# Gate chunks in three passes of rounded parts, and another order of the layer end

**Trace summary.** One profiled execution on the slowest core, in us unless ns is written; L12 is line 12 of the kernel. 1 busy time (PEld: TensorE's weight loads), 2 busy tenths in 40 slices (PEclk: granted clock), 3 DMA queues, 4 the chain that ended last, 5 costly groups with the idle time before them and its releaser, 6 DMA issues.

```text
span 339.1 us, 7009 instructions
## 1 busy us (share of the span) xinstructions
PE 319.1 (94%) x2854; PEld 270.5 (80%) x2854; DVE 219.0 (65%) x493; ACT 96.5 (28%) x202; POOL 41.8 (12%) x81
## 2 busy tenths in 40 slices
PE   3999998999999999889999999999999999969991
PEld 3788887878888898679988888877888889757990
DVE  3488599956435894886759546664742679458544
ACT  5252201151320101563316400133312011165321
POOL 3004850006000002320000000002400000220000
PEclk9699999999999999999999999999999999999997
DMA  7988732232452614999825553232445270794503
GB/s 277 285 292 284 266 95 93 94 95 96 130 124 85 196 59 120 288 171 307 290 67 178 177 201 123 82 105 81 112 119 164 74 198 2 224 274 109 166 3 128
DMA packets 43601, 52.83 MB, mean 156 GB/s; under 512 B 21040, under 2 KB 22640, under 8 KB 43568
## 3 DMA queue, kind: packets, MB, share of 16 engines
q1 hardware_dynamic: 40400, 45.71, 43.9%
q0 software_dynamic: 1728, 6.29, 7.7%
q10 hardware_dynamic: 1440, 0.37, 0.5%
HBM read 47.31 MB, written 4.72 MB: 153 GB/s over the span
## 4 chain that ended last, share of the span: by engine, by line
PE 75%; DVE 9%; DMA 7%; ACT 4%; SPq 2%; issue 1%; POOL 0%; ACTq 0%; DVEq 0%
PE pr L568 45%; PE pr L859 10%; PE pr L589 3%; PE wk L698 2%; DMA w_hi<-in_w_out 2%; DMA u<-y_rows 2%; SPq L443 2%; DVE att L1421 1%; PE wk L713 1%; PE wk L702 1%; DMA parm<-in_par 1%; PE wk L651 1%; DVE ss L1476 1%; PE wk L626 1%; PE wk L638 1%
## 5 line engine op out<-in xcount | busy, mean ns | idle before, releaser
L568 PE MATMUL pr<-h,wring 128*128 128x264 f32 x736 | 171.6, 389 | 0.0
L568 PEld LDWEIGHTS pr<-h,wring 128*128 128x128 f32 x736 | 137.2, 190 | 25.0 <-issue 1.5
L859 PE MATMUL pr<-a_hi,w_hi 128*128 128x264 f32 x96 | 27.6, 288 | 0.0
L859 PE MATMUL pr<-a_lo,w_hi 128*128 128x264 f32 x96 | 27.2, 283 | 0.0
L859 PE MATMUL pr<-a_hi,w_lo 128*128 128x264 f32 x96 | 27.2, 283 | 0.0
L1048 ACT ACTIVATE zs<-pr 128x264 f32<-128x264 f32 x16 | 6.2, 389 | 54.9 <-PE pr L568 52.1
L961 ACT ACTIVATE h<-x 128x264 f32<-128x264 f32 x24 | 9.5, 420 | 32.7 <-DVE x L1579 30.6
L1421 DVE COPY_PREDICATED att<-masks,wk 128x512 f32<-128x512 int32 x20 | 17.7, 952 | 1.0
L859 PEld LDWEIGHTS pr<-a_lo,w_hi 128*128 128x128 f32 x96 | 18.1, 188 | 0.1
L859 PEld LDWEIGHTS pr<-a_hi,w_hi 128*128 128x128 f32 x96 | 18.1, 188 | 0.1
L977 ACT ACTIVATE v<-pr 128x264 f32<-128x264 f32 x12 | 4.7, 389 | 47.3 <-PE pr L568 47.3
(11 more groups left out here) (283 smaller groups left out, 496.9 us busy)
## 6 DMA issues: line engine op xcount, KB each, us to landing
wring<-in_w_in SPq DMA_DIRECT2D x100, 256.0 KB, 3.3
wring<-in_w_out SPq DMA_DIRECT2D x20, 256.0 KB, 3.7
w_hi<-in_w_out POOLq DMA_DIRECT2D x6, 512.0 KB, 5.8
w_lo<-in_w_out POOLq DMA_DIRECT2D x6, 512.0 KB, 7.5
x<-in_xt SPq DMA_DIRECT2D x2, 528.0 KB, 4.7
out_y<-h SPq DMA_DIRECT2D x4, 264.0 KB, 2.1
ss<-in_hg_in SPq DMA_DIRECT2D x2, 512.0 KB, 4.0
qm<-sample_values SPq DMA_DIRECT2D x8, 128.0 KB, 3.5
```

The costliest lines, as they stand in the source:

```text
L568: mm = nc.tensor.matmul(ring_bank(layer, i)[:, 0:TT], wring[:, slot, n, :], act_in[:, k, :], start=(k == 0), stop=(k == KT - 1))
L859: mm = nc.tensor.matmul(ring_bank(layer, i)[:, 0:TT], w[:, j % WSLOTS, n, :], a[:, k, :], start=(k == 0 and p == 0), stop=(k == KT - 1 and ...
```

**Timings so far.**

| what | value |
|---|---|
| time, median of 3 runs | 340.9 us (338.95 to 342.48) |
| the profiled execution, its span | 339.1 us |
| TensorE busy | 319.1 us (94%) |
| VectorE busy | 219.0 us (65%) |
| ScalarE busy | 96.5 us (28%) |
| GpSimd busy | 41.8 us (12%) |
| chain that ended last, by engine | PE 75%, DVE 9%, DMA 7%, ACT 4% |
| chain, by line | L568 (plain chunks) 45%, L859 (three passes) 10% |

**Reference program.**

```python
def mixer_layer(x, pos, ...):
    h = rmsnorm(x, p['norm_w'])
    proj = jnp.einsum('bld,dn->bln', h, p['w_in']).astype(f32)
    (s5_u, s5_z, hg_q, hg_f, hg_i, hg_z, gla_q, gla_k, gla_v, gla_lr, gla_z,
     ret_q, ret_k, ret_v, ret_z) = jnp.split(proj, offs, axis=-1)
    ...
    y = jax.nn.gelu(y.reshape(bn, l, BRANCH))      # S5
    y = y * jax.nn.sigmoid(jnp.einsum('blc,cn->bln', y, w_glu.astype(jnp.float32)))
    ...
    mix = jnp.concatenate([y_s5 * jax.nn.silu(s5_z), y_hg * jax.nn.silu(hg_z),
                           y_gla * jax.nn.silu(gla_z), y_ret * jax.nn.silu(ret_z)], axis=-1)
    out = jnp.einsum('bln,nd->bld', mix, p['w_out'].astype(f32))
    return x + out.astype(x.dtype), (s5_re, s5_im, hg_new, gla_new, ret_new)
```

**Patch.** The 8 gate chunks of a layer are computed as `project_gate`: three matmuls per tile of weights instead of one. ScalarE writes the rounded weights (`g_hi`) and the rounded operand (`x_hi`), GpSimd subtracts to get the low parts of the weights, in place in the ring, and VectorE the low part of the operand, in place of h. The first gate chunk of a layer takes its products with `x_lo` last. The product of the retention scores moves ahead of the first gate chunk. At the layer end the GLU product comes after the head norms, VectorE mixes the six head tiles before the two S5 tiles, and the two plain output products take tiles 2 to 7 first, both of them, and then tiles 0 and 1. ScalarE does the GLU's tanh after the norms, with two more switches of its function table. Of GpSimd's three loads of w_hi the second and third wait until y has come back in rows. The diff, cut (semaphores, the waits of ring slots and `split_used` are left out):

```diff
 FIRST = 2
 SUM_AT = (5, 3)
+MIX_ORDER = (2, 3, 4, 5, 6, 7, 0, 1)
 BL = 32
 NB = TP // BL
...
             return nc.alloc_sbuf_tensor_at(name, [P, *shape], F32R, offset=nc.lookup_mls(first).memorylocations[0].addr)
+        g_hi = [over(f"g_hi{n}", q3, 3, KH, P)[:, n, :, :] for n in range(3)]
+        g_own = sb("g_own", KH, P, dt=F32R)
+        g_hi.append(g_own[:, :, :])
+        g_hi += [over(f"g_hi{n + 4}", k3, 2, KH, P)[:, n, :, :] for n in range(2)]
+        g_lo = over("g_lo", wring, RING, KH, P)
+        x_hi = sb("x_hi", KT, TT, dt=F32R)
+        x_lo = over("x_lo", h, KT, TT)
         w_hi = over("w_hi", qh, WSLOTS, KH, P)
         w_lo = over("w_lo", gates, WSLOTS, KH, P)
...
             return ring_use(layer, j) % RING
+        def gate_slot(layer, j):
+            return (layer * 2 * RCH + 2 * NP + j) % RING
...
         def part_ready(eng, n, k):
-            eng.wait_ge(mix_ready if n % 2 else h_ready, n // 2 * KT + k + 1)
+            if n % 2:
+                eng.wait_ge(mix_ready, n // 2 * KT + MIX_ORDER.index(k) + 1)
+            else:
+                eng.wait_ge(h_ready, n // 2 * KT + k + 1)
         def ring_bank(layer, i):
...
                         if operand is not None:
                             part_ready(pe, operand, k)
-                        mm = nc.tensor.matmul(ring_bank(layer, i)[:, 0:TT], wring[:, slot, n, :], act_in[:, k, :],
+                        mm = nc.tensor.matmul(ring_bank(layer, i)[:, 0:TT], wring[:, slot, n, :], h[:, k, :],
                                               start=(k == 0), stop=(k == KT - 1))
                     mm.then_inc(done if half else half_done, 1)
...
+            def project_gate(layer, i):
...
+                ring_free(pe, layer, i)
+                j = 2 * (i - NP)
+                use[0] += 2
+                bank = ring_bank(layer, i)[:, 0:TT]
+                late = i == NP
+                if late:
+                    pe.wait_ge(xhi_ready, layer + 1)
+                for half in range(2):
+                    pe.wait_ge(glo_ready, layer * 2 * NZ + j + half + 1)
+                    slot = gate_slot(layer, j + half)
+                    for n in range(KH):
+                        k = KH * half + n
+                        nc.tensor.matmul(bank, g_hi[(j + half) % GSLOTS][:, n, :], x_hi[:, k, :], start=(k == 0), stop=False)
+                        nc.tensor.matmul(bank, g_lo[:, slot, n, :], x_hi[:, k, :], start=False, stop=False)
+                        if not late:
+                            mm = nc.tensor.matmul(bank, g_hi[(j + half) % GSLOTS][:, n, :], x_lo[:, k, :], start=False, stop=(k == KT - 1))
+                    if not late:
+                        mm.then_inc(proj_done if half else half_done, 1)
+                if late:
+                    pe.wait_ge(xlo_ready, layer + 1)
+                    for k in range(KT):
+                        half, n = divmod(k, KH)
+                        mm = nc.tensor.matmul(bank, g_hi[(j + half) % GSLOTS][:, n, :], x_lo[:, k, :], start=False, stop=(k == KT - 1))
+                        if n == KH - 1:
+                            mm.then_inc(proj_done if half else half_done, 1)
             def mean_square(n):
...
                         .then_inc(var_done, 1)
+            def project_out_plain(layer):
...
+                slots = []
+                for j in range(2 * PLAIN):
+                    slots.append((use[0] % RING, 16 * (use[0] // RING + 1)))
+                    use[0] += 1
+                for tiles in (MIX_ORDER[0:6], MIX_ORDER[6:8]):
+                    for m in range(PLAIN):
+                        i = NCH + 8 + m
+                        if tiles[0] == MIX_ORDER[0]:
+                            ring_free(pe, layer, i)
+                            for slot, count in slots[2 * m:2 * m + 2]:
+                                pe.wait_ge(w_in_sem[slot], count)
+                        for k in tiles:
+                            if m == 0:
+                                part_ready(pe, 2 * layer + 1, k)
+                            mm = nc.tensor.matmul(ring_bank(layer, i)[:, 0:TT], wring[:, slots[2 * m + k // KH][0], k % KH, :],
+                                                  zs[:, k, :], start=(k == MIX_ORDER[0]), stop=(k == MIX_ORDER[-1]))
+                        mm.then_inc(out_done if k == MIX_ORDER[-1] else half_done, 1)
...
             def project_out(layer, m):
-                if m < PLAIN:
-                    product(layer, NCH + 8 + m, out_done, 2 * layer + 1 if m == 0 else None)
-                    return
                 i = NCH + 8 + m
                 ring_free(pe, layer, i)
-                for half in range(2):
+                for half in ((1, 0) if m == PLAIN else (0, 1)):
                     j = 2 * (m - PLAIN) + half
+                    first = half == (1 if m == PLAIN else 0)
                     if m < PLAIN + BY_DMA:
                         pe.wait_ge(lo_in[m - PLAIN], 16 * (layer + 1))
...
                         pe.wait_ge(wlo_ready, layer * 2 * SPLIT + j - 2 * BY_DMA + 1)
                     if m == PLAIN:
-                        pe.wait_ge(alo_ready, layer * 2 + half + 1)
+                        pe.wait_ge(alo_ready, layer * 2 + 2 - half)
                     for n in range(KH):
                         k = KH * half + n
                         for p, (w, a) in enumerate(((w_hi, a_hi), (w_hi, a_lo), (w_lo, a_hi))):
                             mm = nc.tensor.matmul(ring_bank(layer, i)[:, 0:TT], w[:, j % WSLOTS, n, :], a[:, k, :],
-                                                  start=(k == 0 and p == 0), stop=(k == KT - 1 and p == 2))
-                    mm.then_inc(out_done if half else half_done, 1)
+                                                  start=(first and n == 0 and p == 0), stop=(not first and n == KH - 1 and p == 2))
+                    mm.then_inc(half_done if first else out_done, 1)
             pe.wait_ge(zero_ready, 1)
...
                         pe.wait_ge(rqm_ready, layer + 1)
                         turn(layer, 5, [kd[:, P * b:P * b + P] for b in range(2)])
-                    if i == NP:
                         ret_scores(layer)
                     if i == NP + 1:
...
                 sample_outputs(layer, 0)
                 sample_outputs(layer, 1)
-                project(layer, NCH - 1)
-                glu_gate(layer)
+                project_gate(layer, NCH - 1)
                 ret_means(layer)
                 head_norms(layer)
-                for m in range(KT):
+                glu_gate(layer)
+                project_out_plain(layer)
+                for m in range(PLAIN, KT):
                     project_out(layer, m)
             mean_square(DEPTH)
...
             def high_operand(layer):
-                for half in range(2):
-                    act.wait_ge(mix_ready, layer * KT + KH * half + KH)
+                for half in (1, 0):
+                    act.wait_ge(mix_ready, layer * KT + (6 if half else KT))
                     part = slice(KH * half, KH * half + KH)
                     step(fn(a_hi[:, part, :], zs[:, part, :], ACT.Copy), ahi_ready)
...
+            def input_high(layer):
+                act.wait_ge(h_ready, (layer + 1) * KT)
+                if layer:
+                    act.wait_ge(proj_done, layer * NCH)
+                step(fn(x_hi[:, :, :], h[:, :, :], ACT.Copy), xhi_ready)
...
+            def gate_high(layer, j):
...
+                slot = gate_slot(layer, j)
+                act.wait_ge(w_in_sem[slot], 16 * ((layer * 2 * RCH + 2 * NP + j) // RING + 1))
+                if j < GSLOTS:
+                    if j == 0:
+                        act.wait_ge(s3_ready, layer + 1)
+                        act.wait_ge(q4_ready, layer + 1)
+                elif j % 2 == 0:
+                    act.wait_ge(half_done, layer * (NCH + KT) + NP + (j - GSLOTS) // 2 + 1)
+                else:
+                    act.wait_ge(proj_done, layer * NCH + NP + (j - GSLOTS) // 2 + 1)
+                step(fn(g_hi[j % GSLOTS], wring[:, slot, :, :], ACT.Copy), ghi_ready)
             def norm(n):
...
                 head_queries(layer)
                 evac(layer, C_RV0, v[:, 4, :])
+                input_high(layer)
                 evac(layer, C_RV1, v[:, 5, :])
                 s5_in_rows(layer, C_U0, 0)
                 use_silu()
                 turned(layer, 4, vt[:, :, 4:6, :])
+                gate_high(layer, 0)
+                gate_high(layer, 1)
                 s5_in_rows(layer, C_U1, 1)
                 turned(layer, 5, krt[:, :, :])
+                for j in range(2, GSLOTS):
+                    gate_high(layer, j)
                 for i in range(NP, NCH):
                     if i == NCH - 2:
...
                         act.wait_ge(yb_ready, layer + 1)
                         y_to_rows(act, layer, 1)
-                    if i == NCH - 1:
-                        negated_high(layer)
+                    j = 2 * (i - NP) + GSLOTS
```

(50 more changed lines are left out.)

**Outcome.** New time over old: 1.039, so slower.

The changed kernel took 353.45 us (352.6 to 356.33, 5 runs) against 340.85 us before in the same runs: ratio 1.039, 95% interval 1.034 to 1.044, so it is slower by 12.6 us. The forecast was 327 us. The traces are of single executions, the changed kernel's of one of 356.33 us.

A forecast was written before the change was run, and what follows sets the result against it. TensorE was taken to set the pace through the chunks, with a chain around it at the layer end. Terms 7.2 + 3 + 5 + 2.5 - 3.5, about 14 us off 340.9, gave 327 us, range 320 to 335.

The forecast's parts named there:

- Three-pass chunks cost 0.73 us less each: 16 gate chunks move from 3.63 us plain f32 to 2.90 us in three rounded passes: 11.6 us at most.
- GpSimd should keep up, at 1.04 us per low part: Gate chunks: two low parts per chunk on GpSimd take 2.1 us against TensorE's 2.90.
- Before the S5 outputs faster chunks only wait for VectorE, about 2.2 us per layer lost: Three faster chunks there wait for the DVE chain; some 3.6 us per layer of the 5.8 remain before the layer end.
- The layer end gives 7 us, net: Reordered layer ends: 3 us back in layer 0, 5 in layer 1, 2.5 for y's load, less 3.5 for waiting output products.
- the 3.5 us set aside for output products that wait for w_lo: Layer ends: two w_hi loads and their accumulating loads come later; 3.5 us charged over both layers for waiting output products.
- The way to the other side: GpSimd beside busy DVE takes 2.2 us per low part, 4.4 per chunk: 346 us; slower by over 1% had chance 0.04.

**Why the prediction was wrong.**

The prediction said 327 us, faster by 14; the kernel took 353.45 us against 340.85, slower by 12.6. The main cause is GpSimd's 32 subtractions of 128x512, which lengthen VectorE's operations on SBUF, so that TensorE waits for these and then runs at the lower clock. With each subtraction cut to one column, and the matmuls, waits and other engines' work kept, the changed kernel took 329.2 us, 24.3 less. Put beside the kernel with the new layer end and plain gate chunks, where nothing waits for them, they cost 6.3 us (336.4 to 342.7): there TensorE has 10.9 us of chunks to cover VectorE's chain instead of 8.9, nothing waits for `x_lo`, and the clock fell only in some executions. Between the profiled executions with whole and with cut subtractions lie 24.4 us: 14.8 are TensorE's waits for the S5 chain and `x_lo` (18.3 against 3.5), and some 10 the lower clock (an estimate: per layer 1.9 us behind `x_lo` and 2.3 in the S5 outputs, and 1.6 in one last gate chunk).

Stages of layer 1, from the traces' chains and timelines, in us ("sliver" is the changed kernel with one column per subtraction, "end alone" the new layer end with plain gate chunks):

| stage | before | changed | sliver | end alone |
|---|---|---|---|---|
| end of the last plain chunk ahead of the gate chunks to the S5 turns | 9.1 | 13.3 | 7.8 | 9.1 |
| S5 turns to the S5 outputs | 20.7 | 23.8 | 19.9 | 20.7 |
| S5 outputs and gated outputs | 8.5 | 10.9 | 8.6 | 8.5 |
| from there to the first output product in three passes | 28.3 | 25.9 | 25.9 | 25.6 |

Point by point:

- *Three-pass chunks cost 0.73 us less each.* Nearly right: the three between the S5 inputs and the S5 outputs took 8.9 us where they had taken 10.88, 0.66 each. The loss is not in the passes.
- *GpSimd should keep up, at 1.04 us per low part.* This is the step that failed. GpSimd did keep up (1.54 and 1.73 us per part in the mean, 1.27 to 1.28 with VectorE idle, and no wait of TensorE names it), but it was priced only against TensorE's demand, and what it does to VectorE stood nowhere in the sum. Of the S5 angle operations a TENSOR_SCALAR went from 0.43 to 1.38 us; a scan went from 1.22 to 2.20, and `x_lo` took 3.41 us where it took 2.35 with the subtractions cut. The Trainium skill has the rule, "SBUF — State Buffer", section "Who interferes with whom": a VectorE instruction with two SBUF inputs, or in a 2-port mode, and a GpSimd instruction that reads SBUF exclude each other for the whole instruction, and one with at most one SBUF input outside those modes does not. The trace agrees in kind: scans and subtractions that overlap take 2.2 us each, some 0.3 less than the sum of 1.2 and 1.27, and the operation with an input in PSUM stayed at 0.67 to 0.68 us beside a subtraction.
- *Before the S5 outputs faster chunks only wait for VectorE, about 2.2 us per layer lost.* The mechanism was right and with the sliver the wait is 1.7 us. In the changed kernel VectorE's chain is itself 3.9 us longer (10.7 to 14.6), and the wait 5.7.
- *No term for the operand's low part.* The forecast left out `x_lo` on VectorE. TensorE waited up to 3.6 us for it per layer. With one column of it the kernel took 345.7 us, 7.8 less. But with GpSimd's subtractions cut it costs nothing that the runs can tell: 329.2 us with it and 331.4 without, ratios to the kernel before of 0.968 and 0.966, each within 0.008. So this omission is part of the same cause.
- *No term for the clock.* TensorE ran at the lower level for 3.7 us behind the `x_lo` wait and 4.6 us behind the wait before the S5 outputs; these outputs took 10.9 us in place of 8.5. With the sliver and its wait of 1.7 us they took 8.6. The Trainium skill says in "TensorE: Matmul & The Clock Gate", section "What's actually happening", that a monitor sets the array's clock by how busy it has been recently; the trace agrees in so far as the level fell behind the long waits and not behind the short one.
- *The layer end gives 7 us, net.* Right in direction: alone it gave 4.6 us (341.0 to 336.4). From the end of the last gate chunk to the first product in three passes it took 15.8 and 13.4 us in layer 0, and 16.3 and 13.6 in layer 1, before and after: 2.4 and 2.7 back where 3 and 5 were expected, and 2.5 more for a shorter load of y. In the kernel before TensorE's waits in these stretches come to 2.3 and 3.0 us, in layer 1 2.5 of them for the load of y. The new order moves TensorE's work but takes none of it away, so little more than these waits could come back. Of the 3.5 us set aside for output products that wait for w_lo, 0.7 came. TensorE's wait for the load of y in the kernel before:

```profile
299.53 2.05 PE L820 MATMUL wk<-u,s5m_t 128*128 128x264 f32 x8 [2.53 <-DMA u<-y_rows]
```

- *The way to the other side was 346 us, by GpSimd too slow for TensorE at 2.2 us per part.* The engine was right, the mechanism was not. The parts took 1.5 to 1.7 us, fast enough; the harm went through VectorE, and was larger.

How the terms add up: the layer end alone gave 4.6 us, the three-pass chunks without GpSimd's work another 7.2 by the medians (336.4 to 329.2) and 4.0 by the spans of the profiled executions (334.0 to 330.0; the second was the longest of its four), where 7.2 had been forecast. The 329.2 us are close to the forecast of 327: what is wrong in the sum is mainly the missing term for GpSimd's work, which took 24.3. In layer 1 that is, changed kernel against sliver, 5.5 us up to the S5 turns (VectorE's angle operations and `x_lo` and the slow clock behind them), 3.9 to the S5 outputs and 2.3 in them, 11.7 in all; layer 0 has about the same.

One thing stays open. The last gate chunk of a layer runs its first 3.7 us at the lower clock (granted 0.54) in the changed kernel, where the same place had 1.00 in the kernel before. The chunk takes 4.7 us in place of 3.1, so it costs about 1.6 us each time. It came in all four such chunks traced with GpSimd's subtractions whole (with and without `x_lo`), and in one of the four traced with them cut; with plain chunks and the subtractions beside them it came in one of two, and without them in none of four. So it goes mostly with GpSimd's work, but can come without it. What decides it was not tested.

**What to carry to other kernels.**

GpSimd is not a free engine when VectorE is near the chain: before work is moved to it, list the VectorE operations that run beside it with both inputs in SBUF or as SBUF-to-SBUF copies and scalar operations, and add up to one GpSimd operation's length to each that overlaps (here 0.8 to 1.1 us beside subtractions of 1.27, and 0.5 on a copy). If one of these feeds TensorE, the price can also hold the lower clock behind the longer wait. Checking that the moved work is done in time answers only half of the question.

**What the runs showed of the hardware.**

- A small operation can wait for about the rest of the other engine's large one, in either direction. A VectorE subtraction of 8 elements per partition took 1.23 us behind a GpSimd operation, and 0.17 where GpSimd's subtractions were cut. In the run with one column per subtraction a GpSimd operation of 4 elements took 1.80 us beside `x_lo`, two together took 2.35 us beside VectorE's scans, and the median of all was 0.21:

```profile
88.19 2.35 DVE L1246 TENSOR_TENSOR x_lo<-h,x_hi 128x2112 fp32r<-128x2112 f32 x1
88.81 1.80 POOL L1841 TENSOR_TENSOR g_lo<-wring,g_hi 128x4 fp32r<-128x4 f32 x1 [1.64 <-ACT g_hi L1036]
...
90.56 0.20 POOL L1841 TENSOR_TENSOR g_lo<-wring,g_own 128x4 fp32r<-128x4 f32 x1
```

- In total 32 GpSimd operations of 1.27 us, 41 us of work on an engine that was 12% busy, made the kernel 24.3 us longer than it is with one column of each.
- A wait of TensorE of 1.7 us left its clock at the full level; waits of 3.1 to 5.7 us ahead of the S5 outputs were followed by 1.2 GHz (48 small matmuls in 3.0 to 3.15 us in place of 1.65) in five of the six cases traced. In the sixth, layer 1 of the run with plain gate chunks and GpSimd's subtractions beside them, the fall came a little later. These are single executions: of that run, with waits of 3.1 us, six of ten executions had a mean granted clock of 0.995 against the traced one's 0.97, so there the clock mostly stayed up.
